# Hybrid decoder layer on 8 cores: the sample queries' product with their states, in four column tiles of 32

**Profiler page.** How to read it: one execution, slowest core, us unless ns; L and a number is a source line. 1 busy time by engine, 2 the same in 40 slices (tenths; PEclk the granted TensorE clock), 3 DMA queues, 4 the chain that set the end, 5 groups by cost and what they waited for, 6 DMA issues and landing times.

```text
span 2902.9 us, 43086 instructions; the slowest of 8 cores (2880.2 to 2902.9 us)
## 1 busy us (share of the span) xinstructions
PE 2652.5 (91%) x15802; PEld 1403.6 (48%) x16048; DVE 918.7 (32%) x1900; ACT 547.0 (19%) x1167; POOL 357.5 (12%) x494
## 2 busy tenths in 40 slices
PE   6999999988598499999999988699999999999994
PEld 2466666653344345555545534355455445545542
DVE  2146566556014212222212249111211211121147
ACT  1344334431114311111111015200000000000002
POOL 2010000015010101111011013200000000010005
PEclk9999999999799799999999999899999999999997
DMA  9875544554974444443344471530632264063323
GB/s 165 172 139 128 131 123 110 132 120 80 177 134 79 83 76 73 73 63 60 61 73 73 86 158 55 114 72 17 122 67 51 46 108 73 16 109 73 59 40 130
DMA packets 71162, 269.95 MB, mean 93 GB/s; under 512 B 7984, under 2 KB 10032, under 8 KB 60848
## 3 DMA queue, kind: packets, MB, share of 16 engines
q0 software_dynamic: 54864, 201.45, 41.8%
q1 hardware_dynamic: 16096, 65.74, 6.4%
HBM read 438.70 MB, written 29.88 MB: 161 GB/s over the span
## 4 chain that ended last, share of the span: by engine, by line
PE 76%; DMA 9%; DVE 7%; issue 6%; ACT 2%; POOL 0%; DVEq 0%; another core or an unknown queue 0%; POOLq 0%; ACTq 0%; SPq 0%
PE ps L650 23%; PE ps L607 22%; PE ps L659 10%; PE ps L429 8%; PE ps L399 3%; PE ps L373 2%; PE ps L383 2%; DMA arena<-x_own 2%; DMA arena<-w_mem 2%; PE ps L559 1%; PE ps L496 1%; DMA arena<-ckT 1%; DMA arena<-sgu_wT 1%; DMA arena<-xT_pre 1%; DMA arena<-w_gu 1%
## 5 line engine op out<-in xcount | busy, mean ns | idle before, releaser
L650 PE MATMUL ps<-arena 128*128 128x512 bf16 (+1 forms) x4144 | 686.7, 326 | 25.9 <-DVE arena L1117 12.2
L607 PE MATMUL ps<-arena 128*128 128x512 bf16 (+1 forms) x3792 | 625.3, 325 | 25.4 <-DMA arena<-w_mix 22.1
L650 PEld LDWEIGHTS ps<-arena 128*128 128x128 bf16 x4224 | 355.1, 98 | 357.5 <-issue 27.5
L607 PEld LDWEIGHTS ps<-arena 128*128 128x128 bf16 x3840 | 322.6, 98 | 328.3 <-issue 26.9
L659 PE MATMUL ps<-arena 128*128 128x512 bf16 x1552 | 340.7, 379 | 1.7
L1186 DVE TENSOR_TENSOR arena<-arena,ps 128x512 bf16<-128x512 f32 x132 | 73.1, 555 | 624.1 <-PE ps L650 613.5
L429 PE MATMUL ps<-arena 128*128 128x512 bf16 x1097 | 253.9, 379 | 2.9
L659 PEld LDWEIGHTS ps<-arena 128*128 128x128 bf16 x1584 | 154.8, 98 | 185.9
L886 ACT ACTIVATE arena<-ps 128x512 f32<-128x512 f32 x132 | 64.6, 491 | 875.7 <-PE ps L650 875.7
L847 ACT ACTIVATE arena<-ps 128x512 f32<-128x512 f32 (+1 forms) x144 | 70.6, 491 | 551.7 <-PE ps L607 550.6
L429 PEld LDWEIGHTS ps<-arena 128*128 128x128 bf16 x1152 | 112.5, 98 | 120.7
(11 more groups left out here) (154 smaller groups left out, 2160.4 us busy)
## 6 DMA issues: line engine op xcount, KB each, us to landing
arena<-w_gu POOLq DMA_DIRECT2D x88, 512.0 KB, 7.1
arena<-w_mix POOLq DMA_DIRECT2D x160, 256.0 KB, 9.5
arena<-w_ret POOLq DMA_DIRECT2D x8, 3072.0 KB, 26.7
arena<-w_fd POOLq DMA_DIRECT2D x16, 1152.0 KB, 10.7
arena<-state SPq DMA_DIRECT2D x16, 1024.0 KB, 5.0
st_s<-arena SPq DMA_DIRECT2D x16, 1024.0 KB, 10.2
arena<-w_mem POOLq DMA_DIRECT2D x4, 2048.0 KB, 36.7
arena<-ckT POOLq DMA_DIRECT2D x16, 512.0 KB, 16.2
```

Of the source, the lines that this page charges most:

```text
L607: x = t.matmul(over(p, gi) if src is xT else p[:, 0:n], w[:, k % 8, :], toks(src, k, gi), start=k == 0, stop=k == nk - 1)
L650: x = t.matmul(p[:, 0:n], wgu[(2 * c + q) % 6][:, k, :], mT[:, k, o:o + n], start=k == 0, stop=k == 15)
```

**Old kernel.**

| | us |
|---|---|
| median of 3 executions | 2904.85 (2904.37 to 2907.81) |
| the profiled execution, its span on the slowest core | 2902.9 (cores: 2880.2 to 2902.9) |
| TensorE busy | 2652.5 (91%) |
| TensorE's weight loads busy | 1403.6 (48%) |
| VectorE busy | 918.7 (32%) |
| ScalarE busy | 547.0 (19%) |
| GpSimd busy | 357.5 (12%) |
| retention pipeline, from the first to the last step | about 155 to 620 |

**Computes.**

```python
def step(s, inp):                       # one chunk: 128 tokens of a prompt, 8 of a sample
    qc, kc, vc = inp
    scores = jnp.einsum('bihd,bjhd->bhij', qc, kc) * dmask[None]
    o = (jnp.einsum('bhij,bjhe->bihe', scores, vc)
         + jnp.einsum('bihd,bhde->bihe', qc, s) * q_decay[None, :, :, None])
...
# samples: q (128, 8, 8, 128), state_ret (128, 8, 128, 256)
```

**Change tried.** Sample b's 8 columns lie in columns 8b to 8b+7, so in the quarter of 32 columns number b // 4. The change gives each product only this quarter of `qmk[:, b, :]` as weights (128x32), and as output only those 32 partitions of the PSUM tile. The order becomes 0, 4, 8, 12, 1, 5, 9, 13, ...: four samples in a row belong to four different quarters. The number of products (16), the moving operand (128x256) and the waits stay the same.

```diff
                         t.wait_ge(*qm_act[h])
                         t.wait_ge(*s0_cast[h, 1])
-                        for b in range(16):
-                            x = t.matmul(p[:, 0:256], qmk[:, b, :], s0bf[:, b, :], start=False, stop=b == 15)
+                        for r in range(4):
+                            for q in range(4):
+                                b, at_ = 4 * q + r, slice(32 * q, 32 * q + 32)
+                                x = t.matmul(p[at_, 0:256], qmk[:, b, at_], s0bf[:, b, :], start=False, stop=r == 3)
                         x.then_inc(*o_mm(*it))
```

**Effect.** The kernel needs nearly the same time, 0.41% less.

The median after the change is 2893.26 us, against 2904.61 us for the kernel before on the same chip (2904.85 in the table above); the ratio is 0.9959, 95% interval 0.9946 to 0.9973. By that ratio the kernel is 11.9 us faster.

A forecast was written before the change was run, and what follows sets the result against it. The prediction took TensorE to bound the retention: a 0.48 us floor plus 0.35 gives about 0.85 us a head against 1.74, saving 7 us over eight heads. So 2904.85 - 7 is about 2898 us, 2893 to 2906 in 8 cases of 10.

The forecast's parts named there:

- That the retention is bound by TensorE, so that its time counts there: Retention: TensorE is busy for 57.41 of a 60 us window at full clock, with the DMA engines half idle.
- Four rounds of 109 ns, 0.44 us a head, if the tiles overlap: A head's 16 products with their states: four at a time take 0.44 us where they held TensorE for 1.74.
- An allowance of 0.35 us a head, 2.8 us in all, for going into and out of the tiled arrangement and for loads that no longer hide: Same block: 0.35 us a head added for entering and leaving the tiles and loads not fully hidden, an estimate without a row.
- A floor of 30 ns for each product with its load, from products of 8 columns over the full array: Same block: a product with 8 moving columns and its load take 30 ns, so 16 pairs need 0.48 us a head.
- Little should be lost later: After the block: TensorE's waits for ScalarE's copies, 14.1 us in all, are not around the sample's output, so the saving stays.
- They move forward with it: Later stages: weight loads from memory are issued when buffers come free, so they move forward with the saving; no size of its own.
- The rival in which tiles don't overlap: Same block: stays at 1.74 us a head, time 2905 us; a result within 0.2% was given 0.40.
- the one in which each load waits for the product before it: Same block, without overlap: adds 1.6 us a head, 13 us in all, time 2918; slower by over 0.2% was given 0.07.

**Why the prediction was right in its mechanism and wrong in its size.**

The main cause of the measured gain is that products in different column tiles run at the same time. A column tile here is 32 of the 128 columns of TensorE's array, with the 32 rows of the output that belong to them. The block of 16 products went from 1.74 to 0.55 us a head, which is 9.5 us over eight heads, of a measured gain of 11.9 us (ratio 0.9959, interval 0.9946 to 0.9973). That the overlap does it, and not the narrow form, is shown by two runs: with the narrow form kept but thirteen of the sixteen products sent to one tile, the block took 1.51 us and the kernel 2904.79 us (ratio 0.9996); with two tiles of 64 it took 1.00 us and the kernel 2901.39 us (0.998).

**That the retention is bound by TensorE, so that its time counts there: right.** Undisturbed, the period from head to head fell from 60.3 to 59.1 us, all of the 1.19 us of the block.

**Four rounds of 109 ns, 0.44 us a head, if the tiles overlap: right.** The products start in rounds of four about 0.1 us apart, the last 0.35 us after the first. The Trainium skill, "TensorE: Matmul & The Clock Gate", section "Measured speedup vs the span model", has 2.38 times for three tiles; the traces here agree in kind, with 1.74 / 0.55 = 3.2 times for four tiles and 1.74 / 1.00 = 1.7 times for two.

**An allowance of 0.35 us a head, 2.8 us in all, for going into and out of the tiled arrangement and for loads that no longer hide: the step that failed.** It rested on no row. Added to a floor of 0.48 us for 16 products with their loads, which is the larger of the two bounds (the prediction calls it the lower one), it made 0.83 us, taken as 0.85 us a head, and a saving of 7 us. Measured is 0.55 us, 0.07 us above the floor and 0.11 above the four rounds, and the block saved 9.5 us. Going in cost nothing: from the product ahead of the block to its first one it is 0.232 us before and after. Coming out cost 0.10 us: the next full-width product starts 0.205 us after the last of the block, where it was 0.109. The loads hide: in a window of 0.12 us four products had started and eight weight loads.

**A floor of 30 ns for each product with its load, from products of 8 columns over the full array: it doesn't hold across tiles, but it cost the forecast little.** The 16 products started within 0.35 us, 23 ns apart on the mean, with their loads. With thirteen of the products in one tile they were 108 ns apart.

**"Little should be lost later": half right, and it hid two terms of opposite sign.** In the retention 1.1 us were lost on the mean of the cores (9.5 became 8.4). The samples' output is now sooner than the head's norm gains, whose load is issued behind the store of the head before; VectorE waited up to 13.2 us for them on a core, and TensorE for VectorE. With that load issued sooner no wait for it was left on any core and the retention ended 10.2 us before the old time, so the cause is shown. That is 0.7 us more than the block alone, as the kernel before had such waits too. But the prediction looked at ScalarE's wait alone, which didn't move (14.1 us), and not at VectorE's wait for the gains, which the trace before already had on one core of each pair (6.6 to 10.6 us).

**"They move forward with it", of the later stages: wrong in size.** They got 4.2 us shorter by themselves in the profiles. Two cores of a pair differed by 4.5 us in the time at which the retention ended (each counted from its own first instruction), where it had been 2.7, since the late loads held up the later core more. The wait for the loads of `w_mem`, the first ones behind the retention, fell from 41.4 to 39.0 us on the later cores and from 37.9 to 35.9 on the mean of all, which is about half of the 4.2 us. When the gains were loaded sooner, the cores differed by 0.8 us and this wait was 41.6 us again on the later cores. The rest took 7.6 us longer than after the change, and the kernel took 2898.51 us (ratio 0.9972), 4 us more than after the change by the ratios, whose intervals overlap, and 5 us more by the mean span of the cores. So the repair of one wait seems to have cost more than it brought. Over the eight kernels profiled, the rest was longest where the cores were closest (0.8 us apart, 3.4 us longer than before) and shortest where they were furthest apart (6.0 us, 5.8 us shorter), but neighbours in this order are within the scatter. Why the rest gets shorter stays open. That the two cores compete for memory bandwidth is one reading and not shown: no core was delayed by itself, and no run took the `w_mem` loads away.

So the forecast of 7 us is 2.4 us short in the block, 1.1 us too high in the rest of the retention, and 3 to 4 us short in what follows. The rival in which tiles don't overlap (2905 us) and the one in which each load waits for the product before it (2918 us) are both out, as the block took 0.55 us and not 1.74 or more.

**What to carry to other kernels.**

A product whose weights are zero outside 32 of 128 columns can be cut to those columns and put beside three others; for 256 moving columns that was worth 3.2 times. The order of the products among the tiles mattered little with four in a row for one tile (0.59 against 0.55 us). It can matter with longer rows, as products of other tiles passed three that waited and not four. Work out such a saving from the rounds alone, with a small rest that has a row (here 0.11 us), and look then for what the earlier result will now wait for: a small load issued behind a large store was next in line here. A repair that shortens its own stage can lengthen what follows: the gains loaded sooner took 1.8 us off the retention and the kernel came out about 4 us slower. So judge by the whole run and not by the stage.

**What the runs showed of the hardware.**

- Products for different column tiles overtake each other. With four in a row for the same tile, four still started in each 0.1 us and the block took 0.59 us; strictly in program order the four tiles would have followed one another in 13 rounds of 108 ns, 1.40 us. With thirteen for one tile, the program's last product was the 13th of 16 to start, in all 64 blocks. The Trainium skill, "TensorE: Matmul & The Clock Gate", section "The mechanism", has matmuls start strictly in program order; here the measurement decides, and they didn't.
- In that run three waiting products of one tile were passed and never four: the ones for the other tiles started 5 to 12 ns after the tenth of tile 0, with three of tile 0 still to come.
- The semaphore increment of a product that overtook others still landed behind them, 0.63 us after the start of its product and 0.04 us after the end on record of the last product, against 0.30 us after its product's start where nothing was overtaken.
- The cost beyond the rounds is small whatever the number of tiles: 0.55 us for 4 rounds, 1.00 for 8 and 1.51 for 13 leave 0.12, 0.14 and 0.11 us above 108 ns a round. Most of it lies behind the block: in all these runs the next full-width product starts 0.205 us after the last narrow one, against 0.109 us after a full-width one.
- The cores come in pairs (0 and 1, 2 and 3, ...) of which one ends about 20 us after the other in most runs, 2891 against 2871 us after the change, with either of the two as the later one.
